# Squares of three kinds of RMS norm added up on GpSimd before one product with ones

**Profiler page.** How to read it: one execution, slowest core, us unless ns; L and a number is a source line. 1 busy time by engine, 2 the same in 40 slices (tenths; PEclk the granted TensorE clock), 3 DMA queues, 4 the chain that set the end, 5 groups by cost and what they waited for, 6 DMA issues and landing times.

```text
span 3181.1 us, 45309 instructions; the slowest of 8 cores (3162.9 to 3181.1 us)
## 1 busy us (share of the span) xinstructions
PE 2940.1 (92%) x17688; PEld 1612.6 (51%) x17688; DVE 1799.6 (57%) x2175; ACT 1767.9 (56%) x2207; POOL 1433.0 (45%) x1464
## 2 busy tenths in 40 slices
PE   5899998999999999999979999889999999999997
PEld 1422224665565665666633222246655656556665
DVE  3765455827466583736456555466383756738282
ACT  4489994535455453636354899654453645544342
POOL 2412336426547564535362023364463664735252
PEclk9999999999999999999989999999999999999999
DMA  6511125666465555666652021166655656557675
GB/s 162 90 30 24 20 30 84 102 104 99 76 104 88 92 92 82 106 107 107 111 105 47 14 30 24 20 109 100 107 88 85 104 82 102 91 93 134 108 144 107
DMA packets 97411, 270.83 MB, mean 85 GB/s; under 512 B 10800, under 2 KB 10800, under 8 KB 97200
## 3 DMA queue, kind: packets, MB, share of 16 engines
q0 software_dynamic: 85536, 244.36, 47.8%
q1 hardware_dynamic: 11664, 23.58, 2.4%
HBM read 503.82 MB, written 8.39 MB: 161 GB/s over the span
## 4 chain that ended last, share of the span: by engine, by line
PE 71%; ACT 10%; DVE 8%; issue 6%; DMA 2%; POOL 2%; ACTq 0%; POOLq 0%; DVEq 0%; SPq 0%
PE ps L611 71%; DVE ug L646 4%; ACT pt L626 3%; ACT sq L626 2%; ACT ug L626 2%; ACT ps L626 1%; ACT L626 1%; DMA w<-w_in 1%; DVE hT L646 1%; ACT ev L626 1%; POOL act L636 1%; DVE ev L646 0%; POOL xT L636 0%; POOL w L743 0%; DMA cos<-cosT 0%
## 5 line engine op out<-in xcount | busy, mean ns | idle before, releaser
L611 PE MATMUL ps<-hT,w 128*128 128x346 bf16 (+2 forms) x9344 | 1535.8, 319 | 75.8 <-DVE ug L646 39.7
L611 PEld LDWEIGHTS ps<-hT,w 128*128 128x128 bf16 x9344 | 898.4, 98 | 649.2 <-DVE ug L646 71.6
L646 DVE SCALAR_TENSOR_TENSOR ug<-ps,prm,ug 128x688 f32<-128x688 f32 (+1 forms) x1056 | 956.4, 926 | 319.0 <-ACT ug L626 307.9
L626 ACT ACTIVATE ug<-ps,prm 128x688 f32<-128x688 f32 (+1 forms) x528 | 435.0, 829 | 513.8 <-PE ps L611 511.4
L611 PE MATMUL ps<-act,w 128*128 128x344 bf16 (+1 forms) x4224 | 638.5, 310 | 14.1 <-DVE ug L646 6.2
L626 ACT ACTIVATE pt<-ps,cst 128x1024 bf16<-128x1024 f32 x512 | 554.5, 1115 | 56.9 <-PE ps L611 54.8
L636 POOL TENSOR_TENSOR act<-ug,ug 128x688 bf16<-128x688 f32 (+1 forms) x264 | 435.2, 1649 | 286.3 <-ACT ug L626 271.7
L611 PEld LDWEIGHTS ps<-act,w 128*128 128x128 bf16 x4224 | 413.8, 98 | 223.2 <-DVE ug L646 9.3
L626 ACT ACTIVATE sq<-ps 128x688 bf16<-128x688 f32 (+2 forms) x152 | 104.3, 686 | 486.8 <-PE ps L611 486.4
L611 PE MATMUL ps<-pt,vaug 128*128 128x512 bf16 x1024 | 305.3, 383 | 29.5 <-ACT pt L626 23.7
L743 POOL DMA_DIRECT2D w<-w_up x264 | 151.7, 575 | 289.6 <-PE ps L611 245.8
(11 more groups left out here) (77 smaller groups left out, 2086.0 us busy)
## 6 DMA issues: line engine op xcount, KB each, us to landing
w<-w_up POOLq DMA_DIRECT2D x264, 512.0 KB, 5.7
w<-w_dn POOLq DMA_DIRECT2D x192, 352.0 KB, 5.0
w<-w_in POOLq DMA_DIRECT2D x66, 256.0 KB, 4.7
w<-w_out POOLq DMA_DIRECT2D x64, 256.0 KB, 4.3
xT<-xT SPq DMA_DIRECT2D x32, 256.0 KB, 17.9
yT<-xT SPq DMA_DIRECT2D x16, 344.0 KB, 6.9
cos<-cosT SPq DMA_DIRECT2D x12, 256.0 KB, 3.2
sin<-sinT SPq DMA_DIRECT2D x12, 256.0 KB, 3.5
```

The lines of the kernel that those rows point to most:

```text
L611: self.P.add("pe", lambda e: e.matmul(out.ap, lhsT.ap, rhs.ap, start=start, stop=stop), reads=[lhsT, rhs], writes=[out], cost=max(60.0, 2. ...
L626: op = self.P.add("act", lambda e: e.activation(out=out.ap, in_=in_.ap, func=func, **kw), reads=reads, writes=[out], cost=act_ns(out, len( ...
L646: self.P.add(eng, lambda e: e.scalar_tensor_tensor(out=out.ap, in0=in0.ap, scalar=sc, in1=in1.ap, op0=op0, op1=op1), reads=reads, writes=[ ...
```

**Old kernel.**

| what | before |
|---|---|
| time, median of 3 runs | 3186.78 us (3186.07 to 3194.21) |
| profiled execution: time / span | 3182.7 us / 3181.1 us |
| TensorE matmul (PE) busy | 2940.1 us, 92% of the span, 17688 instructions |
| VectorE (DVE) busy | 1799.6 us, 57% |
| ScalarE (ACT) busy | 1767.9 us, 56% |
| GpSimd (POOL) busy | 1433.0 us, 45% |
| chain that ended last | PE 71%, ACT 10%, DVE 8%, issue 6%, DMA 2%, POOL 2% |
| granted TensorE clock, by core | 0.982 to 0.986 |

**Computes.**

```python
def rmsnorm(x, g):
    xf = x.astype(jnp.float32)
    y = xf * lax.rsqrt(jnp.mean(xf * xf, axis=-1, keepdims=True) + RMS_EPS)
    return (y * g.astype(jnp.float32)).astype(x.dtype)

def conv_ffn(h, w_up, conv_w, w_down):
    up = dwconv3(h @ w_up, conv_w)              # (B,S,2*D_FF)
    u, gt = jnp.split(up, 2, axis=-1)
    return (jax.nn.gelu(gt, approximate=True) * u) @ w_down

for i in range(DEPTH):                          # DEPTH 4, D_MODEL 1024, D_FF 2816
    g = norm_g[i]
    h = rmsnorm(x, g[0])
    mix = attn_shortconv_mixer(h, ...) if i % 2 == 0 else pool_mixer(h, ...)
    x = x + rmsnorm(mix, g[1])
    y = conv_ffn(rmsnorm(x, g[2]), w_up[i], conv_w[i], w_down[i])
    x = x + rmsnorm(y, g[3])
```

**Change tried.** The squares of `evac` go into float32 buffers. Those of output chunks 0 to 6 are added up by GpSimd, the seventh into a bf16 buffer, which goes through the ones once, after chunk 6; the square of chunk 7 goes through the ones by itself, as before. In `prenorm`, where `bufs` is given, all eight squares are added up on GpSimd and only the bf16 total goes through the ones. That is so for the two norms in `closing` (512 tokens each, after each of the two attention mixers) and for the first two ranges behind the MLP of layer 1 (672 and 688 tokens). The buffers lie on those of the up-projection (`ugr`) and of the pooling mixer (`sets`).

```diff
+        self.downb = P.alloc_at(self.tmp_off + 3 * 4 * WMAX, WMAX, BF16, "sum")
...
+        self.lite = self.sets[:3] + [P.alloc_at(self.sets[3].off, WMAX, BF16, "sum")]
...
-    def x_stat(self, u, x0, n):
+    def x_stat(self, u, x0, n, bufs=None):
         for c in range(NCH):
-            sq = self.nxt("sq", self.sqr)
-            self.act(sq(0, n), self.xt(c, x0, x0 + n), AF.Square)
-            self.stat_mm(u, sq, n, c == 0, c == NCH - 1)
+            xv = self.xt(c, x0, x0 + n)
+            if bufs is None:
+                sq = self.nxt("sq", self.sqr)
+                self.act(sq(0, n), xv, AF.Square)
+                self.stat_mm(u, sq, n, c == 0, c == NCH - 1)
+            else:
+                part = bufs[c % 2]
+                whole = bufs[2]
+                self.act((part if c else whole)(0, n), xv, AF.Square)
+                if c:
+                    out = bufs[3] if c == NCH - 1 else whole
+                    self.tt("pool", out(0, n), whole(0, n), part(0, n), ALU.add)
+                if c == NCH - 1:
+                    self.stat_mm(u, bufs[3], n, True, True)
             yield 1
...
-    def evac(self, u, d, n, su, gain, scale=None, last=None):
-        sq = self.nxt("sq", self.sqr)
+    def evac(self, u, d, n, su, gain):
+        part, whole, low = self.ugr[d % 2], self.ugr[2], self.downb
+        if d == NCH - 1:
+            sq = self.nxt("sq", self.sqr)
+        else:
+            sq = part if d else whole
         pv, sv = self.fit(u, n, sq(0, n))
-        self.act(sv, pv, AF.Square, scale=1.0 if scale is None else scale)
+        self.act(sv, pv, AF.Square)
         pv, ev = self.fit(u, n, self.evs[d](0, n))
         self.act(ev, pv, AF.Copy, scale=gain)
-        self.stat_mm(su, sq, n, d == 0, d == NCH - 1)
+        if d == NCH - 1:
+            self.stat_mm(su, sq, n, False, True)
+        elif d:
+            out = low if d == NCH - 2 else whole
+            self.tt("pool", out(0, n), whole(0, n), part(0, n), ALU.add)
+            if d == NCH - 2:
+                self.stat_mm(su, low, n, True, False)
...
-                yield from self.prenorm(f"g{li + 1}_0", heads[k], heads[k + 1] - heads[k])
+                yield from self.prenorm(f"g{li + 1}_0", heads[k], heads[k + 1] - heads[k], bufs=self.lite if k < 2 else None)
...
-            yield from self.prenorm(f"g{li}_2", 2 * 512, 512)
-            yield from self.prenorm(f"g{li}_2", 3 * 512, 512)
+            yield from self.prenorm(f"g{li}_2", 2 * 512, 512, bufs=self.lite)
+            yield from self.prenorm(f"g{li}_2", 3 * 512, 512, bufs=self.lite)
```

More of the change, by code:

```diff
@@ L800, in rstd, with prenorm @@
         self.act(b, a, AF.Exp, scale=-0.5)
-    def x_stat(self, u, x0, n):
+    def x_stat(self, u, x0, n, bufs=None):
         for c in range(NCH):
-            sq = self.nxt("sq", self.sqr)
-            self.act(sq(0, n), self.xt(c, x0, x0 + n), AF.Square)
-            self.stat_mm(u, sq, n, c == 0, c == NCH - 1)
+            xv = self.xt(c, x0, x0 + n)
[12 more added lines that the diff above has]
+                    self.stat_mm(u, bufs[3], n, True, True)
             yield 1
-    def prenorm(self, gname, x0, n, u=3):
-        yield from self.x_stat(u, x0, n)
+    def prenorm(self, gname, x0, n, u=3, bufs=None):
+        yield from self.x_stat(u, x0, n, bufs)
         self.rstd(u, n)
```

**Predicted.** TensorE, busy 92% of the span, was taken to bound the kernel where the change acts. 34 us of products plus some 10 us of vanished waits, less 12 us given back, made 32 us: 3155 us, 8 times in 10 between 3132 and 3176.

**Effect.** Run time went down by 0.54%.

| | before | changed |
|---|---|---|
| median | 3187.95 us (8 runs) | 3174.72 us (8 runs) |
| ratio, with its 95% interval | 1 | 0.9946 [0.9935, 0.9957] |
| forecast | | 3155 us, 3132 to 3176 us |

The changed kernel is faster by 0.54%, 17 us; 32 us were forecast.

A forecast was written before the change was run, and what follows sets the result against it.

The forecast's parts named there:

- 34 us off TensorE's path: Down-projections and norms: 172 products with ones at 0.153 us and 28 at 0.27 us leave TensorE, 34 us.
- 12 us back: Given back where a product now waits for GpSimd or a weight transfer stands behind an add: 12 us.
- strongest way to the other side: GpSimd's in-order adds hold up weight transfers, 4 us lost in each of 12 ranges, about 3235 us; slower 0.09.
- The step that failed: Idle time before products with ones, mostly for ScalarE's square: some 10 us more gained from waits that vanish.

**Why the prediction was right in kind and nearly twice too large.**

**The main cause holds: TensorE's own time.** The kernel became 17 us faster because 200 products left a TensorE that was busy for 92% of the span. The prediction took 34 us off TensorE's path, for 172 products at 0.153 us and 28 at 0.27 us. Averaged over the cores of two profiled executions, TensorE is busy for 28.4 us less (2935.6 to 2907.2 us), although it runs at a lower clock. What the clock costs is estimated as (1 - clock) x span: with mean granted clocks of 0.9831 and 0.9814 that is 53.6 and 58.6 us, 5.0 us more. So 28.4 + 5.0 = 33 us of work are gone; a 344-column product was worth 0.143 us in a stage that is busy throughout. With the products put back and the adds kept, the kernel took 1.0011 [0.9992, 1.0031] of the time before, so without the products' leaving nothing is gained.

**GpSimd's adds are nearly free.** The prediction gave 12 us back, for products that wait for GpSimd and weight transfers behind adds. In the changed kernel TensorE never waited in front of a product that reads a sum (0.0 us idle in all three shapes). Without any of the adds the time was 0.9935 [0.9918, 0.9953] of before, with them 0.9946 [0.9935, 0.9957]: they cost some 3.5 us, and these intervals allow anything from nothing to about 10. Its strongest way to the other side, adds that hold up the weights, did not happen: TensorE's waits for the weights of the down-projection did not grow, 2.8 us before and 2.1 us after, nor did those for the up-projection's, 3.9 and 3.7 us.

**The step that failed: the waits were to shrink by 10 us, and grew by 6.** The prediction spread the idle time before the products with ones evenly over them, and counted some 10 us of it as going with those that leave. They were mostly not those that waited: in six of the twelve down-projections before, TensorE waited 0.0 us in front of such products. The waits stayed (idle 27.2 to 25.8 us before the 344-column ones, although 128 of 352 are gone) and others came. TensorE's mean idle time is 237.6 us before and 243.3 us after; in each trace two cores lack some 85 matmul records, and without these cores it is 235.3 and 241.8 us. Two places are seen in the traces. First, the down-projections beside the pooling mixer: a product between two of the mixer's waits for ScalarE's squares hid a part of a wait. Each of the four in the second and third ranges of layers 0 and 2 now idles 6.1 to 6.3 us instead of 5.4 to 5.5, and the two in the first ranges of layers 1 and 3 idle 5.7 us instead of 4.9, 4.7 us in all. Put back in the first four alone, 6.9 us of products cost the slowest core no time that was seen (0.9938 [0.9909, 0.9966] of before, no more than the changed kernel) and the average core 3.7 us. Second, the first range after attention: the scheduled order now splits the Ln of a norm from its Exp by a GELU, so ScalarE loads tables 9 times in that range instead of 5, and TensorE's idle time there is 9.3 us on average in layer 0 instead of 7.8 (in layer 2 8.9 instead of 8.3). The loads alone do not do it: without the adds the 9 loads are still there, yet in layer 0 TensorE idles 7.2 us and the range takes 116.9 us instead of 121.4. So it is the adds, or the adds and the loads together; which of the two was not tried. ScalarE and one row of VectorE in the changed kernel, core 5, start, length and instruction:

```profile
568.48 1.28 ACT L628 ACT_TABLE_LOAD   x1
569.77 0.66 ACT L628 ACTIVATE ps<-ps,cst 128x512 f32<-128x512 f32 x1
570.36 0.83 ACT L628 ACTIVATE ug<-ps,prm 128x688 f32<-128x688 f32 x1
571.20 1.28 ACT L628 ACT_TABLE_LOAD   x1
572.50 0.78 ACT L628 ACTIVATE ug<-ug 128x688 f32<-128x688 f32 x1
573.29 1.28 ACT L628 ACT_TABLE_LOAD   x1
574.59 0.58 ACT L628 ACTIVATE ps<-ps 128x512 f32<-128x512 f32 x1
575.20 0.75 DVE L648 SCALAR_TENSOR_TENSOR hT<-xT,prm,ps 128x512 bf16<-128x512 f32 x1 [2.08 <-ACT ps L628]
```

TensorE, the same core, the same time:

```profile
571.71 4.03 PE L613 MATMUL ps<-hT,w 128*128 128x346 bf16 x25
578.61 3.67 PE L613 MATMUL ps<-hT,w 128*128 128x346 bf16 x15 [2.88 <-DVE ug L648]
```

The Ln is at 569.77 us, the GELU at 572.50, the Exp at 574.59. VectorE waits 2.08 us for the Exp's result, and TensorE then waits 2.88 us for what VectorE computes after it. Before, one load served Ln and Exp, 1.1 us apart (551.16 and 552.26 us), and in the 30 us after it TensorE waited no longer than 0.54 us at once. The Trainium skill ("ScalarE: Activation LUTs", section "Table sets: the hidden batching unit") says that Ln followed by Exp needs one load, and the kernel before agrees with it.

**A term that the prediction did not have: the clock.** It took every product at the clock of before. The clock fell from a mean of 0.983 to 0.981 in the profiled executions and to 0.979 in the timed ones, and it fell unevenly, 0.976 to 0.985 over the cores where it had been 0.982 to 0.986. The time is that of the slowest core. The average core gained 22.7 us (3173.2 to 3150.5), that is 33.4 - 5.7 of idle time - 5.0 of clock; the slowest core stood 7.9 us above the average before and 14.7 us after, 6.8 us more, and so only 15.9 us of it are seen in the profiled executions, 17 us in the timed ones. Over the timed executions that core stood 8 to 9 us above the average before (on two other chips) and 12.4 us after, so a part of the 6.8 us is chance of the one execution. They are the clock's as well: on the slowest core itself the idle time is alike (241.0 us before on core 7, 242.0 us after on core 5), but (1 - clock) x span is 56.1 us before and 76.8 us after. Between the two cores with a clock of 0.985 the gain is 25.6 us. So in the time that counts, that of the slowest core, the clock took more than the waits.

**What was luck.** The sum was 34 + 10 - 12 = 32 us, and 33.4 - 5.7 - 5.0 - 6.8 = 15.9 us were seen. The 12 us held back for GpSimd were about what the clock took, 5.0 us on the average core and the 6.8 us by which the slowest one fell further behind. The prediction did not name the clock; that the two are alike in size is luck. What is left of the miss in this sum is the term of the waits, 10 us forecast as a gain and 5.7 us measured as a loss. The median of 3174.72 us lies 1.3 us inside the upper end of the range.

**What stays open.** In the second ranges' down-projections the fall of the clock follows the change: it fell in 3 of 16 stages in the changed kernel, in 13 of 32 in two other kernels without these products, and in none of 48 in three kernels that have them in their old places. For the rest of the lower clock this is not shown: with all 200 products back in other places the mean clock was still 0.979, with the down-projection's part alone 0.979, without the adds 0.981. Of the 5.0 us by which the clock cost more in the profiled executions, 2.8 lie in the two first ranges after attention and 2.5 in the six down-projections beside the pooling mixer; the other down-projections gave 2.0 back. Nor do the two parts measured alone (0.17%, and about 0.14% without an interval) add up to 0.54%; they ran on another chip. Whether the clock falls elsewhere because of the new order of work, or by chance of where the waits come to lie, was not tried.

**What to carry to other kernels.**

Matrix work taken from a saturated TensorE is worth its columns where TensorE is busy all the time, 0.143 us for each 344-column product here; where it stands between waits, it is worth about half (1.08 of 1.99 us here), because the wait that it hid comes out, and less than nothing on a core whose clock then falls. So count the products by the stage in which they stand, and look at a stage's idle time before you price them; adds on an engine with room (GpSimd, 45% busy) cost little, some 3.5 us for 173 us of them here, where no product had to wait for its sum. On many cores the gain is that of the slowest one, and the granted clock of each core belongs in the sum.

**What the runs showed of the hardware.**

- During a row of four waits of 0.91 us with products between them TensorE's clock fell to 1.2 GHz on core 5 (6.8 us of that stage); on core 0 of the same execution the same sequence kept 2.4 GHz. The Trainium skill ("TensorE: Matmul & The Clock Gate", Part 1) says that a monitor sets the clock by how busy TensorE has been recently, and that the number of slow matmuls at a kernel's start varies from run to run. That the outcome also differs between cores, in the middle of a kernel, is what these two cores show.
- GpSimd's adds of 688 float32 columns took 1.64 us each beside a busy VectorE, as before (1.65 us for the same shape), and VectorE's whole busy time did not change (1799.6 and 1801.0 us): 173 us more on GpSimd slowed neither engine.
- An activation started 0.01 us after its 1.28 us table load had ended (569.77 us after 568.48 + 1.28). The Trainium skill ("ScalarE: Activation LUTs", "What ACT_TABLE_LOAD costs") has the same time for the load, 1283 ns, and a drain of about 1380 ns besides; no such time is seen in this trace behind the load, and the instruction before the load at 571.20 us had ended 0.01 us earlier.
